# First rows turned by row tile through four banks, and bias and row maximum in one VectorE operation

**Profile.** How to read it: one execution, slowest core, us unless ns; L and a number is a source line. 1 busy time by engine, 2 the same in 40 slices (tenths; PEclk the granted TensorE clock), 3 DMA queues, 4 the chain that set the end, 5 groups by cost and what they waited for, 6 DMA issues and landing times.

```text
span 3342.6 us, 44683 instructions
## 1 busy us (share of the span) xinstructions
PE 3193.2 (96%) x17782; PEld 2266.4 (68%) x17782; DVE 1764.2 (53%) x3105; ACT 786.7 (24%) x1721; POOL 682.6 (20%) x680
## 2 busy tenths in 40 slices
PE   8999899999999899999999989999999999999999
PEld 4634545687678678888855435457866776888887
DVE  3257398144544456675513664970555434766753
ACT  2232323222423211010012233231233332101000
POOL 0010322201221243341001004122012222333410
PEclk9999999999999999999999999999999999999999
DMA  5222256634132132222223214557241321322222
GB/s 164 83 86 75 87 205 199 248 95 146 64 112 74 42 130 84 93 76 76 89 87 117 78 49 167 167 176 258 79 143 56 133 77 55 115 76 85 86 73 75
DMA packets 270420, 365.98 MB, mean 109 GB/s; under 512 B 32830, under 2 KB 167230, under 8 KB 270084
## 3 DMA queue, kind: packets, MB, share of 16 engines
q1 hardware_dynamic: 226844, 260.33, 23.6%
q0 software_dynamic: 21504, 75.51, 6.8%
q10 hardware_dynamic: 21864, 27.28, 2.3%
HBM read 312.77 MB, written 50.31 MB: 109 GB/s over the span
## 4 chain that ended last, share of the span: by engine, by line
PE 85%; DVE 8%; ACT 4%; issue 2%; DMA 1%; ACTq 0%; POOL 0%; DVEq 0%; POOLq 0%
PE ps L2775 28%; PE ps L475 24%; PE ps L469 16%; PE ps L1804 1%; PE ps L1266 1%; DVE arena L1100 1%; DVE arena L1099 1%; PE ps L1285 1%; PE ps L466 1%; PE ps L1326 1%; ACT branchT L1368 1%; PE ps L998 1%; PE ps L969 1%; DMA g_both<-in_norm_g 1%; PE ps L980 1%
## 5 line engine op out<-in xcount | busy, mean ns | idle before, releaser
L475 PE MATMUL ps<-hT,ring 128*128 128x272 f32 x3072 | 756.3, 400 | 30.3 <-ACT xT L529 10.8
L475 PEld LDWEIGHTS ps<-hT,ring 128*128 128x128 f32 x3072 | 576.3, 193 | 169.3 <-issue 29.8
L469 PE MATMUL ps<-ring,hT 128*128 128x512 f32 (+2 forms) x1312 | 556.5, 566 | 20.0 <-ACT stage L555 14.5
L469 PEld LDWEIGHTS ps<-ring,hT 128*128 128x128 f32 (+1 forms) x1312 | 222.9, 189 | 251.3 <-issue 219.4
L2775 PE MATMUL ps<-hT,ring 128*128 128x272 f32 x1136 | 275.7, 392 | 0.0
L475 PE MATMUL ps<-branchT,ring 128*128 128x272 f32 x1024 | 249.7, 399 | 9.8 <-ACT arena L524 5.0
L2775 PEld LDWEIGHTS ps<-hT,ring 128*128 128x128 f32 x1136 | 215.8, 190 | 44.5
L475 PEld LDWEIGHTS ps<-branchT,ring 128*128 128x128 f32 x1024 | 193.0, 192 | 60.4 <-ACT arena L524 10.7
L2775 PE MATMUL ps<-arena,ring 128*128 128x272 f32 x720 | 172.7, 393 | 0.5 <-issue 0.5
L2775 PEld LDWEIGHTS ps<-arena,ring 128*128 128x128 f32 x720 | 136.6, 190 | 29.4 <-issue 1.3
L1099 DVE MAX8 branchT<-arena 32x8 f32<-32x2080 f32 x64 | 148.2, 2316 | 2.2
(11 more groups left out here) (510 smaller groups left out, 4759.3 us busy)
## 6 DMA issues: line engine op xcount, KB each, us to landing
ring<-in_w_in SPq DMA_DIRECT2D x44, 2048.0 KB, 8.5
ring<-in_w_gu SPq DMA_DIRECT2D x44, 1024.0 KB, 6.9
spill<-stage ACTq DMA_DIRECT2D x72, 256.0 KB
arena<-spill SPq DMA_DIRECT2D x16, 1024.0 KB, 5.2
ring<-in_w_branch SPq DMA_DIRECT2D x16, 1024.0 KB, 5.4
ring<-in_w_down SPq DMA_DIRECT2D x8, 1536.0 KB, 6.6
ring<-in_w_down SPq DMA_DIRECT2D x8, 1280.0 KB, 5.9
ring<-in_w_out SPq DMA_DIRECT2D x4, 2048.0 KB, 9.9
```

The source lines that it names most:

```text
L469: mm = pe.matmul(bank[0:m, 0:w], (gx if scaled_later else hT)[:, c, t0:t0 + m], slot3(j)[:, c, 0:w], start=(c == 0), stop=(c == kn - 1))
L475: mm = pe.matmul(bank[:, 0:HALF], slot3(j)[:, c, at:at + P], src, start=(c == 0), stop=(c == kn - 1))
```

**Timings so far.**

- median of 3 runs: 3344.99 us (3342.24 to 3346.87)
- profiled execution: its own time: 3344.37 us
- profiled execution: span: 3342.6 us
- mean granted clock of TensorE: 0.99
- TensorE matmuls (PE) busy: 3193.2 us, 96%
- weight loads (PEld) busy: 2266.4 us, 68%
- VectorE (DVE) busy: 1764.2 us, 53%
- ScalarE (ACT) busy: 786.7 us, 24%
- chain that ended last: PE 85%, DVE 8%, ACT 4%, issue 2%, DMA 1%

**Reference program.**

```python
def trunk_layer(x, pos, lp, states, past):
    h = rmsnorm(x, lp['norm1'])
    (a_q, a_k, a_v, a_iq, a_ik, a_iw, ...) = jnp.split(h @ lp['w_in'], SPLIT_POINTS, axis=-1)
...
def sparse_attention_block(q, iq, iw, keys_k, keys_v, keys_i, q_pos, k_pos, topk):
...
    top_score, idx = lax.top_k(score, topk)
    valid = top_score > 0.5 * MASK_VALUE
...
    s = jnp.einsum('bqgrd,bqkgd->bqgrk', qg, k_sel) * A_HEAD_DIM ** -0.5
    s = jnp.where(valid[:, :, None, None, :], s, MASK_VALUE)
    p = jax.nn.softmax(s, axis=-1)
    o = jnp.einsum('bqgrk,bqkgd->bqgrd', p, v_sel)
...
def hgrn_lower_bounds(lb_param):
    p = jax.nn.softmax(lb_param.astype(F32), axis=0)
    return jnp.cumsum(p, axis=0) - p[0]
```

**Modification.** Three things are changed. The prologue loads the rows tile by tile and the first weights in four parts, turns each row tile in two units of four chunks through four banks, squares from PSUM, loads the gain by contiguous rows and turns it on TensorE, and mixes the first products (chunks 0 and 1) among the turns; the other chunks of the first four output tiles follow in `a_norm`, chunk by chunk over the four row tiles. The lower-bound arithmetic (`lbt`) and the row numbers of the pages move from the prologue to behind the first `hT`. In both attentions one `tensor_tensor_reduce` writes the negated biased scores and their minimum, and the exponential reads them with scale -1.

```diff
-        def first_weights(sp, l):
-
-            src = inp["w_in"][slice(l, l + 1)].rearrange("o (c p) n -> p (o c) n", p=P)[:, :, A_Q:A_Q + 512]
-            return sp.dma_start(slot3(0), src)
+        def first_weights(sp, l, c0=0, c1=KC):
+
+            src = inp["w_in"][slice(l, l + 1)].rearrange("o (c p) n -> p (o c) n", p=P)[:, c0:c1, A_Q:A_Q + 512]
+            return sp.dma_start(slot3(0)[:, c0:c1, :], src)
...
-            if c == 0 and k == 0:
-                pe.wait_ge(S("first_in"), 16 * (layer[0] + 1))
+            if c % 2 == 0 and k == 0 and layer[0] == 0:
+                pe.wait_ge(of((0, "p"), f"first_part{c // 2}"), 16)
+            if c == 0 and k == 0 and layer[0]:
+                pe.wait_ge(S("first_in"), 16)
             if c == 0 and bank_before[k] < 0 and layer[0]:
                 ff_freed(pe, bank_of[k])
             scaled_later = name == "aq" and at < NT
-            if k == 0:
-                pe.wait_ge(S("gx_ready"), KC * layer[0] + c + 1)
+            if k < NT and c % 4 == 0 and layer[0] == 0:
+                pe.wait_ge(S("gx_ready"), 2 * k + c // 4 + 1)
+            if k == 0 and layer[0]:
+                pe.wait_ge(S("gx_ready"), KC + c + 1)
             if k == NT:
                 pe.wait_ge(S("h_ready"), c + 1)
             bank = ps[bank_of[k]]
...
+        XBANKS = (0, 1, 4, 6)
+        UNITS = 2 * NT + 1
...
                 @begin.sync
                 def _(sp):
                     sp.dma_start(cst[:, 0:2 * P + 2], inp["consts"][:, 0:2 * P + 2]).then_inc(S("consts_in"), 16)
-                    sp.dma_start(xnat[:, 0:4, :], inp["x_prompt"].rearrange("o (t p) d -> p (o t) d", p=P)).then_inc(S("x_in"), 16)
-                    sp.dma_start(xnat[0:NS, 4, :], inp["x_sample"].rearrange("b t d -> (b t) d")).then_inc(S("x_in"), 16)
-                    first_weights(sp, 0).then_inc(S("first_in"), 16)
+                    sp.dma_start(g1nat[0:2 * KC, :], inp["norm1_g"].rearrange("l (c p) -> (l c) p", p=P)).then_inc(S("g1_in"), 16)
+                    prompt = inp["x_prompt"].rearrange("o (t p) d -> p (o t) d", p=P)
+                    sp.dma_start(xnat[:, 0, :], prompt[:, 0, :]).then_inc(S("x_in0"), 16)
+                    sp.dma_start(xnat[:, 1, :], prompt[:, 1, :]).then_inc(S("x_in1"), 16)
+                    first_weights(sp, 0, 0, 2).then_inc(S("first_part0"), 16)
+                    sp.dma_start(xnat[:, 2, :], prompt[:, 2, :]).then_inc(S("x_in2"), 16)
+                    sp.dma_start(xnat[:, 3, :], prompt[:, 3, :]).then_inc(S("x_in3"), 16)
+                    sp.dma_start(xnat[0:NS, 4, :], inp["x_sample"].rearrange("b t d -> (b t) d")).then_inc(S("x_in4"), 16)
+                    for i in range(1, 4):
+                        first_weights(sp, 0, 2 * i, 2 * i + 2).then_inc(S(f"first_part{i}"), 16)
+                    sp.dma_start(lbt[:, :], inp["lb_param"].rearrange("(o l) n -> o (l n)", o=1).broadcast_to([P, 2 * 512])).then_inc(S("lb_in"), 16)
                     sp.dma_start(pages_, inp["page_table"].rearrange("(o b) c -> o (b c)", o=1).broadcast_to([P, NB * NPG])).then_inc(S("pages_in"), 16)
                     sp.dma_start(cst[:, 2 * P + 2:NCONST], inp["consts"][:, 2 * P + 2:NCONST]).then_inc(consts_rest_in, 16)
 
...
                 @begin.tensor
                 def _(pe):
+                    def turn(tt):
+                        pe.wait_ge(S(f"x_in{tt}"), 16)
+                        t0, m = tiles[tt]
+                        for u in (2 * tt, 2 * tt + 1) if tt < NT else (2 * NT,):
+                            if u >= 4:
+                                pe.wait_ge(S("x_squared"), u - 3)
+                            for c in range(4) if tt < NT else range(KC):
+                                dst = ps[XBANKS[u % 4]][:, c * m:c * m + m]
+                                mm = pe.transpose(dst, xnat[0:m, tt, (u % 2 * 4 + c) * P:(u % 2 * 4 + c) * P + P], ident[0:m, 0:m])
+                            mm.then_inc(S("x_turned"), 1)
+
                     pe.wait_ge(S("consts_in"), 16)
+                    pe.wait_ge(S("g1_in"), 16)
+                    pe.transpose(ps[5][:, 0:2 * KC], g1nat[0:2 * KC, :], ident[0:2 * KC, 0:2 * KC]).then_inc(S("g1_turned"), 1)
+                    turn(0)
+                    turn(1)
+                    for c in range(2):
+                        for k in range(2):
+                            product(pe, k, c)
+                    turn(2)
+                    turn(3)
+                    turn(4)
+                    for c in range(2):
+                        for k in range(2, NT):
+                            product(pe, k, c)
 
                 @begin.scalar
                 def _(act):
+                    for u in range(UNITS):
+                        tt = u // 2
+                        t0, m = tiles[tt]
+                        cs = slice(u % 2 * 4, u % 2 * 4 + 4) if tt < NT else slice(0, KC)
+                        src = ps[XBANKS[u % 4]][:, 0:(4 if tt < NT else KC) * m].rearrange("p (c n) -> p c n", n=m)
+                        act.wait_ge(S("x_turned"), u + 1)
+                        act.activation(xT[:, cs, t0:t0 + m], src, ACT.Copy).then_inc(S("x_taken"), 1)
+                        act.activation(squared[:, cs, t0:t0 + m], src, ACT.Square).then_inc(S("x_squared"), 1)
...
+                    dve.wait_ge(S("g1_turned"), 1)
+                    vch.link(dve, dve.tensor_copy(g1_both[:, :], ps[5][:, 0:2 * KC]))
+                    for u in range(2 * NT):
+                        t0, m = tiles[u // 2]
+                        cs = slice(u % 2 * 4, u % 2 * 4 + 4)
+                        dve.wait_ge(S("x_taken"), u + 1)
+                        dve.tensor_tensor(gx[:, cs, t0:t0 + m], xT[:, cs, t0:t0 + m], bc(g1_both[:, cs], 2, m), ALU.mult).then_inc(S("gx_ready"), 1)
+                    for tt, (t0, m) in enumerate(tiles):
+                        dve.wait_ge(S("x_squared"), min(2 * tt + 2, UNITS))
+                        ins = dve.tensor_reduce(squares1[:, t0:t0 + m], squared[:, :, t0:t0 + m].rearrange("p c n -> p n c"), AX, ALU.add)
                     ins.then_inc(S("squares_in"), 1)
...
+        squares1, squared = brT[:, 7, :], brT[:, 8:16, :]
         prologue()
+
...
+        def shift_lb(dve):
+            l0, l1, tmp = lbt[:, 0:512], lbt[:, 512:1024], brT_[:, 8 * T:8 * T + 512]
...
+        def exp_lb(act):
...
+        def finish_lb(dve):
...
+        def find_rows(dve):
...
+            if l == 0:
+                shift_lb(dve)
+                find_rows(dve)
+                finish_lb(dve)
             dve.wait_ge(S("params_in"), 16 * 13)
             vch.link(dve, dve.tensor_copy(lb, lbt[:, l * 512:l * 512 + 512]))
             vch.link(dve, dve.tensor_scalar(oml, lb, -1.0, 1.0, ALU.mult, ALU.add))
...
                     if l:
                         sp.wait_ge(of((0, "f"), "product_taken"), 6 * 34)
                     else:
-                        sp.wait_ge(of((0, "p"), "x_taken"), KC)
+                        sp.wait_ge(of((0, "p"), "x_taken"), UNITS)
                     sp.dma_start(saved_x, xT).then_inc(S("x_saved"), 16)
                     stream(sp, J["ikiw"] + 3, l)
...
                     if l:
                         pool.wait_ge(of((0, "f"), "product_done"), len(ff_order[0]))
                     else:
-                        pool.wait_ge(of((0, "p"), "x_turned"), KC)
+                        pool.wait_ge(of((0, "p"), "x_turned"), UNITS)
                     for a in (qn, kn, vn, iwn):
                         ins = pool.memset(a[:, 4, :], 1.0)
                     pool.memset(ikd[:, 4, :, :], 1.0)
...
 
                 @a_norm.tensor
                 def _(pe):
-                    fill_to("pe", pe, starts[2])
-                    rms_pe(pe, l)
+                    if l:
+                        fill_to("pe", pe, starts[2])
+                        rms_pe(pe, l)
+                    else:
+                        pe.wait_ge(of((0, "p"), "x_squared"), UNITS)
+                        for c in range(2, KC):
+                            if c == 4:
+                                rms_pe(pe, l)
+                            for k in range(NT):
+                                product(pe, k, c)
+                        done["pe"] = starts[NT]
                     finish_to("pe", pe, "ikiw")
 
                 @a_norm.scalar
...
                     rms_act(act, 1)
                     act.wait_ge(S("a_padded"), 1)
                     keep_at.update(qn=qn, kn=kn, vn=vn, ikd=ikd, iwn=iwn, iqT=iqT)
+                    if l == 0:
+                        take_to("act", act, NT)
+                        exp_lb(act)
                     finish_to("act", act, "ikiw")
             starts_at[0] = starts[END["ikiw"]]
...
 
                         def probs(h):
                             n = i * 8 + h
-                            act.wait_ge(S("att_max"), n + 1)
+                            act.wait_ge(S("att_biased"), n + 1)
                             if n >= 2:
```

(73 more changed lines are left out.)

**Estimate beforehand.** TensorE, busy for 96% of the span, was taken to bound the kernel. From 3345 us, 11.5 for the prologue, 4 for the prompt attention and 1 for the sample attention came off: 3328.5 us, between 3320 and 3337.

**Outcome.** Run time went down by 0.69%.

| | before | after |
|---|---|---|
| median | 3345.93 us (3342.24 to 3346.96, 4 runs) | 3323.22 us (3317.03 to 3325.09, 4 runs) |
| ratio to before | | 0.9931 (0.9914 to 0.9948) |
| profiled execution: its own time | 3344.37 us | 3324.41 us |
| profiled execution: span | 3342.6 us | 3322.6 us |
| PE busy | 3193.2 us | 3184.2 us |

The change makes the kernel 22.7 us faster by the medians, 20.0 us by the two profiled executions.

The account below looks back on a forecast made before the run.

Parts of the forecast that it names:

- the joined operation in the prompt attention: Prompt attention: each head loses one reduction, 686 ns at the longest width; TensorE gains about 2 us a layer, 4 in both.
- The prologue: Start of the kernel: sample tile near 45 us instead of 56.5, a gain of 11 to 12 us.
- the first product: Prologue: TensorE's first product estimated at 9.5 us, against 25.28 before.
- the turns of the later row tiles: Prologue: turns of the later tiles add 3.5 us to the 28.0 us of products.
- a slow start of 2: Prologue: 2 us added for a slow start, as in the 15.71 against 13.98 of before.
- a wait for ScalarE of 1: Prologue: one wait of TensorE for ScalarE, 1 us, added before the sample tile.
- handed its whole gain on to the end: Prologue to end: TensorE's order of work passes the gain of 11 to 12 us on to the kernel's end.
- The lower-bound work that moved to VectorE: Behind the first normalized rows: about 10 us of VectorE's work moves there, where nobody waits yet.
- The joined operation's cost: Prompt attention: if the joined operation costs what the addition did (687 ns), VectorE saves some 31 us over 64 heads.
- What the joined operation gives back to TensorE: Prompt attention: TensorE fills in with other products, so only about 2 us a layer is gained, 4 in both.
- the wait that the forecast counted: Prompt attention: before the second pair of scores of each row tile, 6.9 us in four waits; about 2 us goes.
- The sample attention: Sample attention: TensorE hardly waits; two reductions saved per layer give some 1 us in all.

**Why the prediction was right in direction and range, and short by some five us.**

The forecast was 3328.5 us, a gain of 16.5; the kernel took 3323.22, a gain of 22.7. The main cause is the one it named: TensorE begins its first products earlier, at 8.55 us instead of 25.28, and the first output tile of the 32 sample rows starts at 42.09 instead of 56.46. This makes up 14.2 of the 20.0 us between the two profiled executions, and with the prologue alone changed the kernel took 3332.27 us, 12.4 less than before. The second cause is the joined operation in the prompt attention, which alone took the kernel to 3332.41 us, 12.2 less, where the forecast gave it 5.

The two gains look alike by the medians, but not at one clock. A run's time multiplied by its mean granted clock is nearly the same for every run of a kernel. For the kernel before it lies between 3308 and 3313 us in 25 runs whose times lie between 3339.63 and 3350.13. The means of this product are an estimate of what each kernel takes at one clock, good to about 1 us:

| kernel | runs | time x granted clock, us |
|---|---|---|
| before | 25 | 3310 |
| gain's load alone | 10 | 3308 |
| prologue alone | 6 | 3298 |
| joined operation alone | 6 | 3303 |
| whole change | 4 | 3291 |
| whole change, all turns ahead of the products | 4 | 3292 |
| whole change, two banks | 5 | 3294 |
| whole change, turns held until all rows are in | 4 | 3300 |

At one clock the prologue gives 12 us, the joined operation 7, and both together 19, their sum. The other 4 of the 22.7 us are a higher granted clock, for which the forecast had no term.

**The prologue: right, and 3 us too small.** The forecast had the start of the sample rows' tile near 45, a gain of 11 to 12 us; its own terms add up to 45.7, a gain of 10.8. The trace has 42.09 against 56.46, a gain of 14.4. Its terms against the trace: the first product was put at 9.5 and came at 8.55; the turns of the later row tiles were put at 3.5 and took 2.45 (12.44 to 14.89); a slow start of 2 and a wait for ScalarE of 1 together came to 1.4, what is left of the 33.5 us from the first product to the tile after 28.0 of products, 1.7 of sums and 2.45 of turns. Of that 1.4, 0.6 are waits for VectorE (0.18 and 0.40). The forecast handed its whole gain on to the end; of the 14.3 us that the prologue alone has at the first attention, 12.0 reach the end of its profiled execution. The lower-bound work that moved to VectorE costs 0.2 us at most up to the first attention: the distance is 14.4 at the tile and 14.2 at the turns of q and k. Before, the first weight loads of the products took 0.34 us each and fell to 0.19 only at 28.8 us: TensorE was at 1.2 GHz until then and at 2.4 GHz after. In the changed kernel the first two took 0.30 together already at 8.45. The timeline of weight loads, first before:

```profile
26.27 0.34 PEld L469 LDWEIGHTS ps<-ring,arena 128*128 128x128 f32 x1 [0.52 <-issue]
27.12 0.34 PEld L469 LDWEIGHTS ps<-ring,arena 128*128 128x128 f32 x1 [0.52 <-issue]
27.97 0.34 PEld L469 LDWEIGHTS ps<-ring,arena 128*128 128x128 f32 x1 [0.52 <-DVE arena L717]
28.81 0.19 PEld L469 LDWEIGHTS ps<-ring,arena 128*128 128x128 f32 x1 [0.50 <-issue]
```

and in the changed kernel:

```profile
5.27 3.21 PEld L697 LDWEIGHTS ps<-cst,arena 128*128 128x128 f32 x16 [1.97 <-DMA arena<-in_x_prompt]
8.45 0.30 PEld L473 LDWEIGHTS ps<-ring,arena 128*128 128x128 f32 x2
```

**What in the prologue earns it.** With the turns held until all rows were in, the tile came 7.1 us later: half of the gain is the start at the first row tile. The other half is cheaper turns: 40 turns and the wait behind them took 12.5 us before, and the turns take 5.7 in the changed kernel, while the first half of the products takes 15.5 in both. With two banks instead of four the tile came 4.6 us later, some 1.7 of them at half clock. With all turns ahead of the products it came only 0.7 us later. Loading the gain by rows, alone on the kernel before, left the time at 3344.02 us (ratio 0.9998, 0.9987 to 1.001), some 2 us less at one clock. Yet that load stood in the chain of waits with 23.3 us. Its 8 KB took 23.3 us to land by columns, from ScalarE's queue, and by rows, from SyncE's, 4.1 in that kernel and 1.8 in the changed one; ScalarE's queue moved 144 packets instead of 2208, for 8 KB of 2048 elements. The Trainium skill, "DMA: Bandwidth & Descriptors", "Rules for kernel authors", says that a last dimension that isn't contiguous becomes a descriptor for each element; the 2064 packets fewer agree.

**The joined operation's cost: right.** It takes 689 ns at 512 columns where the addition took 687, and the reduction is gone. In the two prompt attentions VectorE's busy time falls by 29.1 us, where the forecast said some 31 for the 64 heads (eight heads by four row tiles, in two layers). Over the whole kernel it falls by 30.5; that it is so near 31 is chance, as it also holds the sample attention and the new prologue.

**What the joined operation gives back to TensorE: the step that failed.** The forecast counted one reduction for each of the four waits a layer, 2 us, 4 in both. Three kernels with the addition and the maximum apart (before, with the gain's load alone, with the prologue alone) and five with them joined were profiled, two layers each. From the first logits of the prompt attention to the first of the sample attention the six stages apart took 205.0 us on average (203.3 to 206.9), the ten joined ones 199.3 (198.0 to 201.0): 5.7 us a layer, not 2. Half of it, 2.9 us, is time without a matmul, which fell from 22.0 to 19.1; the wait that the forecast counted is 1.8 of that in the first layer (6.9 to 5.1) and 2.0 in the second (7.0 to 5.0), so its 2 us a layer was right for that wait. The other half, 2.8 us, is TensorE's busy time for the same instructions: its clock is at half speed for less of the stage, 13.7 to 20.5 us in each of the six, 10.2 or 13.7 in each of the ten. The forecast had no term for that. The time without a matmul separates all sixteen stages, 21.4 us or more apart and 19.6 or less joined; the time at half clock overlaps, as one of the six has 13.7 and so have four of the ten. That the shorter waits cause the higher clock is the likely reading, and it is argued, not shown: VectorE's and ScalarE's instructions changed with them. Over whole kernels the mean granted clock was 0.9896 in 41 runs apart and 0.9907 in 23 joined, worth some 3.7 us, less than the 5.6 of the two stages. The Trainium skill, "TensorE: Matmul & The Clock Gate", "HAM oscillation — how this bites in real kernels", describes a TensorE whose clock is throttled when it waits for a DMA between bursts of matmuls. These stages agree in kind, with a mean granted clock of 0.95 and 0.96 before and 0.97 after; the waits that their traces name are for ScalarE and VectorE, and none is over 2.7 us.

**The sample attention: right in size.** The forecast gave it 1 us. From the first spread of its bias (582.7 and 561.6) to the first turn of its probabilities (595.1 and 573.9) the stage takes 12.4 us before and 12.3 after, though two reductions of 2.3 us are gone. By the end of that attention 0.4 to 0.8 us is gained in the first layer, at most 0.2 in the second.

**What is given back.** By the start of the same instructions in both traces, the gain is 21.3 us behind the first layer's prompt attention, 24.2 behind the second's and 20.0 at the end. The loss lies where the two kernels do the same work. Outside the two prompt attentions the clock records have some 30 us at half clock before and 41 after; where TensorE is busy throughout, 11 us more at half clock cost some 5.4 us, an estimate, and 5.2 are lost. The last part can be placed: behind the second layer's last scan the distance falls from 23.3 to 20.0 us, and there the clock is granted at 0.96 over 89 us after and 1.00 before. Runs of one kernel differ in the same way: with the joined operation alone, six runs spread over 13 us, from 3327.84 at a mean granted clock of 0.993 to 3340.71 at 0.989. Whether any of the loss belongs to the change isn't settled.

**What to carry to other kernels.**

Read what a long entry in the chain of waits really holds up: if the engine's program order puts other work ahead, removing the entry gives little until the order changes too. Where TensorE bounds a kernel, price a wait that is removed not only by its length, but look in the windows whether the stage ran at a granted clock below 1; in these stages the clock gave back as much as the waits. Where runs of a kernel spread more than the change is worth, compare time multiplied by granted clock: here it put two banks at some 3 us behind four, where the times of one kernel spread over 14. Start work on the first tile that lands, with enough banks that the engine which empties them doesn't hold the start up; mixing in later work mattered far less.

**What the runs showed of the hardware.**

- TensorE's clock can rise behind nothing but turns. With 16 of them from 5.27 us, products started at 2.4 GHz at 8.45 (0.30 us for two weight loads). With all 40 turns ahead of the products, and pauses of 0.20 and 0.33 us for rows, it was at 2.4 GHz when the products started at 12.84 (0.30 us again). With the new prologue alone the same 16 turns were followed by two weight loads of 0.55 us, and the clock rose about a microsecond later, so it isn't certain from run to run. Before, 40 turns from 12.79 us, with a gap of 0.33 us between weight loads in each 1.28, then a wait of 2.15, ended at 1.2 GHz, and the clock rose only at 28.8, behind products. What kept it down there wasn't isolated. The Trainium skill, "TensorE: Matmul & The Clock Gate", "Part 4: PE-mode transpose", says that transposes don't engage the full clock as they don't count as busy in the same way; the first two of these traces show the full clock behind turns alone.
- The clock fell again for short waits: with two banks, 1.5 us of waits in 4 us were followed by four products at 5.40 us instead of 3.96, the weight loads at 0.34 us instead of 0.19.
- Most of the spread between runs of one kernel goes with the granted clock. 25 runs of the kernel before lie between 3339.63 and 3350.13 us; multiplied by their mean granted clock (0.988 to 0.991) they lie between 3308 and 3313.
- One tensor_tensor_reduce on VectorE reads PSUM and SBUF, writes 512 columns and keeps their minimum in 689 ns, with 83 ns for the read of the minimum. In the sample attention it takes 686 ns with a constant as its start and 748 with the running minimum of the piece before.
